# A Conformer block in a fused transformer kernel: pw1 units of one gate and one value chunk, depthwise taps on four engines, layer norm sums around the mean of the first chunk

## The chip, the cores and the metric

The kernel runs on one core of one Trainium2 chip. The metric is the device time of one execution in microseconds (us); lower is better. The engines of a core are TensorE (PE; its weight loads are listed as PEld), VectorE (DVE), ScalarE (ACT), GpSimd (POOL) and SyncE (SP), which here only issues DMAs. Each runs its own instruction stream in order, and waits on semaphores for the others.

## The reference

Four blocks run one after the other on x of shape (1, 512, 1024) in fp32: a gated convolution with an MLP, a mixer of attention and pooling with a feed-forward part, the Conformer block, and a second feed-forward part. The change touches the Conformer block alone:

```python
def causal_dwconv(x, w, b):                     # w: (31, 1024), one filter of 31 taps per channel
    y = lax.conv_general_dilated(x, w[:, None, :], window_strides=(1,), padding=[(30, 0)], ...)
    return y + b

def conformer_conv(h, w_pw1, dw_w, dw_b, ln_g, ln_b, w_pw2):
    a, g = jnp.split(h @ w_pw1, 2, axis=-1)     # w_pw1: (1024, 2048)
    u = a * jax.nn.sigmoid(g)
    u = causal_dwconv(u, dw_w, dw_b)
    u = jax.nn.silu(layer_norm(u, ln_g, ln_b))  # mean and variance over the 1024 channels
    return u @ w_pw2                            # (1024, 1024)
```

## The kernel before, in words

Activations lie with channels on the partitions: a chunk is 128 channels by 512 positions, and there are eight. Weights come in units of 256 columns. For each unit SP loads `RAW` (1 MB), ACT rounds it in two halves to `WH` (`hi_half`), DVE makes the remainder `WL` (`lo_half`), and PE runs `product`: for 8 chunks of the input and 2 output banks three matmuls (WH by XH, WH by XL, WL by XH), so 48 in all. Units are double buffered, and so are their banks: the product of unit u needs the lo halves of u and the emptied banks of u-2.

In the Conformer block, units alternate. A gate unit holds the gate columns of two chunks, a value unit the value columns of the same two. DVE copies the gates out of PSUM (L1044), ACT takes the sigmoid (L630), DVE multiplies the value banks by it into `UPAD` (L1047), a buffer with 30 zero columns ahead of each chunk. Then come 31 taps per chunk. A chunk's first 21 are done by DVE (`taps`, L1061 to L1069: even taps into `CV`, odd taps into `R`, one instruction of 128x512 each); the last 10 by PE, as matmuls with diagonal matrices `DG` that ACT builds (L640, L1310). For the last two chunks the split is 17 and 14. DVE adds the odd sum (L1071), the PE bank (L1074), and adds the chunk to the running sum `SQ` (L1078). On PE the order is product(2), taps of chunk 0, product(3), taps of chunk 1, and so on in a loop written with Fori; on DVE taps of a chunk and the window of the next unit alternate.

The layer norm follows in two passes: one matmul with ones over `SQ` gives the mean (L1157, `channel_sum`), DVE subtracts it from each chunk (L1096), ACT squares (L404), DVE sums the squares (L707), a second matmul gives the variance, ACT takes ln and exp (L412, L414). DVE scales (L1103), ACT does silu (L665) and rounds to `XH` (L668), DVE makes `XL` (L1109), and the first product of pw2 starts.

GpSimd does nothing in this block. Its one stretch of adds in the program is the windowed sums of the pooling mixer (L371).

## Time and profile before

| | |
|---|---|
| time, median of 3 runs | 1927.6 us (1927.34 to 1927.82) |
| the profiled execution: time, span | 1930.68 us, 1928.5 us |
| PE busy | 1758.4 us (91%) |
| DVE busy | 1133.4 us (59%) |
| ACT busy | 659.1 us (34%) |
| POOL busy | 21.1 us (1%) |
| mean granted TensorE clock | 0.945 of full speed |
| first matmul of pw1, first matmul of pw2 | 1304.93 us, 1497.12 us |

The share of an engine is its busy time over the whole span; the block that changes is a tenth of it and has to be read by itself. A time of an instruction in the rows is its own start to end; successive instructions of one engine overlap by some hundredths, so the spacing of two starts ("pitch") is what one more instruction costs. An fp32 matmul with a 128x512 operand is listed as two pieces.

### The profile page before, as it was taken

What the parts mean: (1) busy time and instruction counts of PE and PEld (TensorE: products, weight loads), DVE (VectorE), ACT (ScalarE), POOL (GpSimd) and SP (SyncE); (2) the same over time, 40 slices, a digit from 0 to 9 for tenths busy, and PEclk for the clock granted to TensorE, in tenths of its full rate; (3) what the DMA queues carried; (4) which work ended last, traced back from release to release, by engine and by line L of the source; (5) the groups of instructions that cost most, each with busy time, mean ns of one, the idle gap of its engine ahead of it and who ended that gap; (6) DMA issues with size and microseconds to landing.
All of it is one profiled execution on the core that took longest, in us unless ns stands there. A gap on an engine that the chain in (4) does not pass through costs nothing.

```text
span 1928.5 us, 22151 instructions
## 1 busy us (share of the span) xinstructions
PE 1758.4 (91%) x7628; PEld 1411.1 (73%) x7628; DVE 1133.4 (59%) x1740; ACT 659.1 (34%) x967; POOL 21.1 (1%) x52
## 2 busy tenths in 40 slices
...
DMA packets 172275, 176.00 MB, mean 91 GB/s; under 512 B 2984, under 2 KB 171180, under 8 KB 172220
## 3 DMA queue, kind: packets, MB, share of 16 engines
...
## 4 chain that ended last, share of the span: by engine, by line
PE 87%; DVE 7%; ACT 2%; issue 2%; DMA 1%; DVEq 0%; SPq 0%; ACTq 0%
PE PSUM L1137 25%; PE PSUM L1138 25%; PE PSUM L1139 25%; PE PSUM L1310 3%; DVE SQ L707 1%; PE PSUM L1263 1%; PE PSUM L1165 1%; PE PSUM L1157 1%; PE PSUM L1280 1%; DMA XROW<-in_x 1%; DVE X L756 1%; DMA ARAW<-in_ada_w 1%; PE PSUM L1204 1%; PE PSUM L1264 0%; DVE TA L729 0%
## 5 line engine op out<-in xcount | busy, mean ns | idle before, releaser
L1137 PE MATMUL PSUM<-XH,WH 128*128 128x512 f32 x1504 | 594.5, 395 | 24.4 <-DVE XL L738 11.4
L1138 PE MATMUL PSUM<-XL,WH 128*128 128x512 f32 x1504 | 589.7, 392 | 0.0
L1139 PE MATMUL PSUM<-XH,WL 128*128 128x512 f32 x1504 | 589.3, 392 | 0.0
L391 ACT ACTIVATE WH<-RAW 128x1024 fp32r<-128x1024 f32 x280 | 287.3, 1052 | 870.5 <-PE PSUM L1139 853.0
L1137 PEld LDWEIGHTS PSUM<-XH,WH 128*128 128x128 f32 x1504 | 285.4, 190 | 93.7 <-issue 34.1
L694 DVE TENSOR_TENSOR WL<-RAW,WH 128x1024 fp32r<-128x1024 f32 x280 | 335.5, 1222 | 8.3 <-ACT WH L391 8.3
L1138 PEld LDWEIGHTS PSUM<-XL,WH 128*128 128x128 f32 x1504 | 285.5, 190 | 61.0 <-issue 1.9
L1139 PEld LDWEIGHTS PSUM<-XH,WL 128*128 128x128 f32 x1504 | 285.1, 190 | 59.8
L1137 PE MATMUL PSUM<-HH,WH 128*128 128x512 f32 x672 | 264.2, 393 | 6.2 <-DVE HL L1016 5.8
L1138 PE MATMUL PSUM<-HL,WH 128*128 128x512 f32 x672 | 263.4, 392 | 0.0
L1139 PE MATMUL PSUM<-HH,WL 128*128 128x512 f32 x672 | 263.4, 392 | 0.0
L992 DVE COPY ZP<-PSUM 128x512 f32<-128x512 f32 x88 | 56.7, 687 | 168.9 <-PE PSUM L1139 168.9
L1137 PEld LDWEIGHTS PSUM<-HH,WH 128*128 128x128 f32 x672 | 127.4, 190 | 35.2 <-DVE WL L694 6.6
L1139 PEld LDWEIGHTS PSUM<-HH,WL 128*128 128x128 f32 x672 | 127.2, 189 | 26.8
L1138 PEld LDWEIGHTS PSUM<-HL,WH 128*128 128x128 f32 x672 | 127.3, 189 | 26.4
L767 DVE TENSOR_TENSOR X<-PSUM,X 128x512 f32<-128x512 f32 (+1 forms) x64 | 41.3, 686 | 177.1 <-PE PSUM L1139 177.1
L1003 DVE SCALAR_TENSOR_TENSOR TA<-ZP,VCOL,TA 128x512 f32<-128x512 f32 x176 | 120.2, 748 | 0.0
L1310 PE MATMUL PSUM<-UPAD,DG 128*128 (+1 forms) x176 | 78.3, 602 | 3.4 <-ACT DG L640 3.4
L1157 PE MATMUL PSUM<-SQ,ONES 128*128 128x512 f32 x20 | 19.2, 1057 | 65.6 <-DVE SQ L707 63.1
L876 DVE TENSOR_SCALAR TA<-PSUM 128x512 f32<-128x512 f32 x32 | 20.6, 686 | 86.9 <-PE PSUM L1139 86.9
L722 DVE SCALAR_TENSOR_TENSOR MACC<-ARAW,small,MACC 128x256 f32<-128x256 f32 x140 | 67.9, 485 | 5.0
L585 ACT ACTIVATE TA<-ZP,VCOL 128x512 f32<-128x512 f32 x88 | 66.7, 805 | 0.0
...
## 6 DMA issues: line engine op xcount, KB each, us to landing
RAW<-in_ffn_w_up SPq DMA_DIRECT2D x44, 1024.0 KB, 5.1
ARAW<-in_ada_w SPq DMA_DIRECT2D x24, 1024.0 KB, 5.2
RAW<-in_mlp_w_in SPq DMA_DIRECT2D x16, 1024.0 KB, 5.7
RAW<-in_mlp_w_out SPq DMA_DIRECT2D x16, 1024.0 KB, 5.3
RAW<-in_ffn_w_down SPq DMA_DIRECT2D x16, 1024.0 KB, 5.2
RAW<-in_sc_w_in SPq DMA_DIRECT2D x12, 1024.0 KB, 5.1
RAW<-in_odd_w_pw SPq DMA_DIRECT2D x12, 1024.0 KB, 5.3
RAW<-in_even_w_in SPq DMA_DIRECT2D x8, 1024.0 KB, 5.9
```

Of the source, the lines that this page charges most:

```text
L391: act.activation(WH[:, j, a:b, :], RAW[:, j, a:b, :], ACT.Copy).then_inc(s_hi, 1)
L585: act.activation(TA[:, c, :], ZP[:, c, 2:T + 2], ACT.Identity, scale=col(f"fw{layer}2", it * 2 + (half + 2 * first + c)), bias=col(f"fb{la ...
L694: tt(WL[:, j, a:b, :], RAW[:, j, a:b, :], WH[:, j, a:b, :].bitcast(F32), ALU.subtract).then_inc(s_lo, 1)
L722: stt(dst, w, s, dst, ALU.mult, ALU.add).then_inc(s_as if k < 7 else s_ad, 1)
L767: ins = dve.tensor_copy(d, src) if first else tt(d, src, d, ALU.add)
L992: dve.tensor_copy(ZP[:, c, 2:T + 2], banks(j, c)).then_inc(f_z, 1)
L1003: stt(TA[:, c, :], ZP[:, c, tap:tap + T], col(f"fw{layer}{tap}", it * 2 + (half + 2 * first + c)), TA[:, c, :], ALU.mult, ALU.add).then_in ...
L1137: pe.matmul(o, wh, mh[:, k, :], start=(k == 0), stop=False)
L1138: pe.matmul(o, wh, ml[:, k, :], start=False, stop=False)
L1139: mm = pe.matmul(o, wl, mh[:, k, :], start=False, stop=(k == kn - 1))
L1157: pe.matmul(PS_[:, ST_BANK, :], ONES[:, :], SQ[:, :], start=True, stop=True).then_inc(s_ss, 1)
L1310: mm = pe.matmul(PS_[:, 6 + c, :], DG[:, c, k, :], UPAD[:, ds(it * 2 + c, 1), tap:tap + T].rearrange("p a t -> p (a t)"), start=(k == 0), ...
```

## The change

A pw1 unit now holds 128 value columns and 128 gate columns of the same chunk, loaded by two DMAs of 512 KB. The sigmoid reads PSUM, so the gate copies go, and chunk n is ready after unit n. All loops over units are unrolled.

The 31 taps of chunk n are shared by `TAPS_PE`, `TAPS_ADD` and the rest. DVE keeps 18 (15 and 10 for the last two chunks), PE has 3 (6 and 12). Another 10 (9 for the last) are scaled by ACT, one instruction each, the first into `CP` and the others into a ring of 8 buffers `PRD`; POOL adds the ring into `CP`. PE's bank is copied into the ring too, and POOL adds it. DVE then has one add per chunk (`chunk`) in place of the PSUM add and the SQ add.

The layer norm takes both sums in one pass. The mean over the 128 channels of chunk 0 is subtracted from every chunk by one more matmul with a matrix of -1/128 (`MASK`), which goes into the tap bank. For each chunk ACT squares it and PE adds chunk and square with two matmuls with ones into two banks. After the last chunk the variance is mean square minus squared mean. The mean is subtracted by DVE for two chunks and by POOL for six.

```diff
-TAPS_PE = 10
-TAPS_PE_LAST = 14
+TAPS_PE = (3, 3, 3, 3, 3, 3, 6, 12)
+TAPS_ADD = (10, 10, 10, 10, 10, 10, 10, 9)
+TAPS_DVE = tuple(TAPS - a - b for a, b in zip(TAPS_PE, TAPS_ADD))
+RING = 8
...
+def scaled_tap(n, k):
+
+    return sum(TAPS_ADD[:n]) + n + k
+
+
+def added_tap(n, k):
+
+    return scaled_tap(n, k) - n - (1 if k >= 0 else 0)
...
+        DG = at("DG", 172.5, [P, 2, max(TAPS_PE), P])
+        CP = at("CP", 48, [P, 8, T])
+        PRD = at("PRD", 64, [P, RING, T])
...
-            with sp.Fori(0, 4) as it:
-                load(it * 2 + U_PW1, 0, pw1, it * UW + D)
-                load(it * 2 + (U_PW1 + 1), 1, pw1, it * P + it * P)
+            pw1 = pw1.rearrange("p k (h n) -> p k h n", h=2)
+            for n in range(DC):
+                sp.wait_ge(s_lo, (U_PW1 + n) * 2 - 2)
+                sp.dma_start(RAW[:, n % 2, :, 0:P], pw1[:, :, 0, n * P:n * P + P]).then_inc(s_raw[n % 2], 16)
+                sp.dma_start(RAW[:, n % 2, :, P:UW], pw1[:, :, 1, n * P:n * P + P]).then_inc(s_gate[n % 2], 16)
...
+            pool.wait_ge(a_s, 8 * (HEADS // 2))
+            pool.memset(MASK[:, :], -1.0 / P).then_inc(g_k, 1)
+            for n in range(DC):
+                if n:
+                    at_ = added_tap(n, -1)
+                    pool.wait_ge(g_p, scaled_tap(n, -1) + 1)
+                    pool.wait_ge(g_a, at_)
+                    pool.tensor_tensor(CP[:, n - 1, :], CP[:, n - 1, :], PRD[:, at_ % RING, :], ALU.add).then_inc(g_a, 1)
+                for k in range(1, TAPS_ADD[n]):
+                    at_ = added_tap(n, k)
+                    pool.wait_ge(g_p, scaled_tap(n, k) + 1)
+                    if at_:
+                        pool.wait_ge(g_a, at_)
+                    pool.tensor_tensor(CP[:, n, :], CP[:, n, :], PRD[:, at_ % RING, :], ALU.add).then_inc(g_a, 1)
+            pool.wait_ge(n_d, 2)
+            for c in range(2, DC):
+                pool.tensor_tensor(CV[:, c, :], CV[:, c, :], SQ[:, :], ALU.subtract).then_inc(n_p, 1)
...
-            def gate_unit(it):
-                u = it * 2 + U_PW1
-                hi_half(u + 2, 0, 0)
-                hi_half(u + 2, 0, 1)
-                for c in range(2):
-                    act.wait_ge(g_c, it * 2 + (c + 1))
-                    act.activation(TF[:, c, :], TA[:, c, :], ACT.Sigmoid).then_inc(g_s, 1)
...
-            def diagonals(it, c, n):
-
-                act.wait_ge(g_u, it * 2 + 2)
-                for k in range(n):
-                    act.activation(DG[:, c, k, :], IDENT[:, :], ACT.Copy,
-                                   scale=col("dw_w0", it * 2 + (8 * (TAPS - n + k) + c))).then_inc(g_d, 1)
+            def ring(at_):
+
+                if at_ >= RING:
+                    act.wait_ge(g_a, at_ - RING + 1)
+                return PRD[:, at_ % RING, :]
...
+            def square_chunk(n):
...
+                    act.wait_ge(g_z, 1)
+                if n >= 2:
+                    act.wait_ge(n_s, n - 1)
+                act.activation(TA[:, n % 2, :], CV[:, n, :] if n else CP[:, 0, :], ACT.Square).then_inc(n_q, 1)
...
+            for n in range(DC):
+                j = n % 2
+                act.wait_ge(s_mm, U_PW1 + n + 1)
+                if n >= 2:
+                    act.wait_ge(g_u, n - 1)
+                act.activation(TF[:, j, :], PS_[:, 2 * j + 1, :], ACT.Sigmoid).then_inc(g_s, 1)
+                hi_half(U_PW1 + n + 2, j, 0)
+                hi_half(U_PW1 + n + 2, j, 1)
+                if n >= 2:
+                    act.wait_ge(g_m, n - 1)
+                for k in range(TAPS_PE[n]):
+                    act.activation(DG[:, j, k, :], IDENT[:, :], ACT.Copy,
+                                   scale=col("dw_w0", 8 * (TAPS - TAPS_PE[n] + k) + n)).then_inc(g_d, 1)
+                if n:
+                    act.wait_ge(g_m, n)
+                    act.activation(ring(added_tap(n, -1)), PS_[:, 7 - j, :], ACT.Copy).then_inc(g_p, 1)
+                act.wait_ge(g_u, n + 1)
+                for k in range(TAPS_ADD[n]):
+                    tap = TAPS_DVE[n] + k
+                    dst = ring(added_tap(n, k)) if k else CP[:, n, :]
+                    act.activation(dst, UPAD[:, n, tap:tap + T], ACT.Copy, scale=col("dw_w0", 8 * tap + n)
+                                   ).then_inc(g_p, 1)
+                if n >= 2:
+                    square_chunk(n - 2)
...
-            act.wait_ge(s_ss, ST_MEAN + 1)
-            act.activation(R[:, :], PS_[:, ST_BANK, :], ACT.Copy, scale=1.0 / D).then_inc(n_m, 1)
...
-            for c in range(DC):
-                square(ST_VAR, c, CV[:, c, :])
-            rms(ST_VAR, 1.0 / D)
+            square_chunk(DC - 2)
+            square_chunk(DC - 1)
+            act.wait_ge(n_1, 1)
+            act.activation(TF[:, 0, :], PS_[:, ST_BANK, :], ACT.Square, scale=1.0 / D).then_inc(n_d, 1)
+            act.activation(SQ[:, :], PS_[:, ST_BANK, :], ACT.Copy, scale=1.0 / D).then_inc(n_d, 1)
+            act.wait_ge(n_v, 1)
+            act.activation(R[:, :], R[:, :], ACT.Ln, bias=sc_(S_EPS)).then_inc(n_l, 1)
+            act.wait_ge(n_l, 1)
+            act.activation(R[:, :], R[:, :], ACT.Exp, scale=-0.5).then_inc(n_r, 1)
...
+                if c >= 2:
+                    act.wait_ge(s_x, 48 + c - 1)
+                act.activation(TF[:, c % 2, :], CV[:, c, :] if c else CP[:, 0, :], ACT.Silu, scale=col("ln_g", c),
+                               bias=col("ln_b", c)).then_inc(n_a, 1)
...
-            def pw1_window(it, j):
...
-                for c in range(2):
-                    if j == 0:
-                        dve.tensor_copy(TA[:, c, :], banks(j, c)).then_inc(g_c, 1)
-                    else:
-                        dve.wait_ge(g_s, it * 2 + (c + 1))
-                        tt(UPAD[:, ds(it * 2 + c, 1), PADU:], PS_[:, 2 * j + c:2 * j + c + 1, :], TF[:, c:c + 1, :],
-                           ALU.mult).then_inc(g_u, 1)
-                dve.wait_ge(g_u if j else g_c, it * 2 + 2)
+            def pw1_window(n):
+
+                j = n % 2
+                dve.wait_ge(s_mm, U_PW1 + n + 1)
+                dve.wait_ge(g_s, n + 1)
+                tt(UPAD[:, n, PADU:], PS_[:, 2 * j, :], TF[:, j, :], ALU.mult).then_inc(g_u, 1)
...
-            def taps(it, c, done, n):
...
+            def taps(n, first, last):
...
                     if tap == 0:
-                        dve.tensor_scalar(dst, src, col("dw_w0", it * 2 + c), col("dw_b", it * 2 + c), ALU.mult,
-                                          ALU.add).then_inc(g_v, 1)
+                        dve.tensor_scalar(CV[:, n, :], src, w, col("dw_b", n), ALU.mult, ALU.add).then_inc(g_v, 1)
...
-                dve.wait_ge(g_v, done + n)
-                tt(dst, dst, odd, ALU.add).then_inc(g_o, 1)
-                dve.wait_ge(g_o, it * 2 + (c + 1))
-                dve.wait_ge(g_m, it * 2 + (c + 1))
-                tt(dst, PS_[:, 6 + c:7 + c, :], dst, ALU.add).then_inc(g_a, 1)
-                dve.wait_ge(g_a, it * 2 + (c + 1))
-                dve.wait_ge(s_sqa, it * 2 + (9 * ST_MEAN + 1 + c))
-                sq = SQ[:, :].rearrange("p (a t) -> p a t", a=1)
-                tt(sq, sq, dst, ALU.add).then_inc(s_sqa, 1)
...
+            def odd_taps(n):
+
+                dve.wait_ge(g_v, sum(TAPS_DVE[:n + 1]))
+                tt(CV[:, n, :], CV[:, n, :], R[:, :], ALU.add).then_inc(g_o, 1)
+
+            def chunk(n):
+
+                dve.wait_ge(g_o, n + 1)
+                dve.wait_ge(g_a, added_tap(n + 1, -1) + 1)
+                tt(CV[:, n, :], CV[:, n, :], CP[:, n, :], ALU.add).then_inc(g_x, 1)
...
+            for n in range(DC):
+                if n == 0:
+                    dve.wait_ge(s_zero, 5)
+                pw1_window(n)
+                if n == 2:
+                    dve.wait_ge(g_n, 1)
+                    tt(CP[:, 0, :], CV[:, 0, :], PS_[:, COL_BANK, :], ALU.add).then_inc(g_z, 1)
+                taps(n, 0, 8)
+                if n:
+                    chunk(n - 1)
+                taps(n, 8, TAPS_DVE[n])
+                odd_taps(n)
+            last = DC - 1
+            dve.wait_ge(g_o, DC)
+            dve.wait_ge(g_a, added_tap(last, TAPS_ADD[last]))
+            tt(CV[:, last, :], CV[:, last, :], CP[:, last, :], ALU.add).then_inc(g_o, 1)
+            dve.wait_ge(g_o, DC + 1)
+            dve.wait_ge(g_m, DC)
+            tt(CV[:, last, :], CV[:, last, :], PS_[:, 7, :], ALU.add).then_inc(g_x, 1)
...
+            dve.wait_ge(n_s, DC)
+            dve.wait_ge(n_d, 1)
+            stt(R[:, :], PS_[:, COL_BANK, :], 1.0 / D, TF[:, 0, :], ALU.mult, ALU.subtract).then_inc(n_v, 1)
...
-            dve.wait_ge(n_m, 1)
-            clear_sum(ST_VAR)
-            for c in range(DC):
-                tt(CV[:, c, :], CV[:, c, :], R[:, :], ALU.subtract).then_inc(s_xu, 1)
-                if c >= 1:
-                    add_square(ST_VAR, c - 1)
-            add_square(ST_VAR, DC - 1)
-            dve.wait_ge(s_r, ST_VAR + 1)
...
+            def normed(c):
+                dve.wait_ge(*((n_c, c + 1) if c < 2 else (n_p, c - 1)))
+                tt(chunk_(c), chunk_(c), R[:, :], ALU.mult).then_inc(n_t, 1)
...
             for c in range(2):
...
+                tt(chunk_(c), chunk_(c), SQ[:, :], ALU.subtract).then_inc(n_c, 1)
+            dve.wait_ge(n_r, 1)
...
-            def taps(it, c, first, n):
...
+            def taps(n):
+
+                first = sum(TAPS_PE[:n])
+                o = PS_[:, 6 + n % 2, :]
+                pe.wait_ge(g_u, n + 1)
+                if n >= 2:
+                    pe.wait_ge(g_p, scaled_tap(n - 1, -1) + 1)
...
+                if n:
+                    pe.wait_ge(g_x, 1)
+                    mm = pe.matmul(o, MASK[:, :], CV[:, 0, :], start=False, stop=True)
...
-            for j in range(2):
-                product(U_PW1 + j, j, XH, XL, 8, s_x, 40)
-            with pe.Fori(0, 3) as it:
-                for c in range(2):
-                    product(it * 2 + (U_PW1 + 2 + c), c, XH, XL, 8, s_x, 40)
-                    taps(it, c, it * (2 * TAPS_PE) + c * TAPS_PE, TAPS_PE)
-            for c in range(2):
-                taps(3, c, 6 * TAPS_PE + c * TAPS_PE_LAST, TAPS_PE_LAST)
-            channel_sum(ST_MEAN)
-            channel_sum(ST_VAR)
+            def sums(n):
+
+                pe.wait_ge(*((g_x, n + 1) if n else (g_z, 1)))
+                mm = pe.matmul(PS_[:, ST_BANK, :], ONES[:, :], CV[:, n, :] if n else CP[:, 0, :], start=(n == 0),
+                               stop=(n == DC - 1))
+                if n == DC - 1:
+                    mm.then_inc(n_1, 1)
+                pe.wait_ge(n_q, n + 1)
+                mm = pe.matmul(PS_[:, COL_BANK, :], ONES[:, :], TA[:, n % 2, :], start=(n == 0), stop=(n == DC - 1))
+                mm.then_inc(n_s, 1)
+
+            pe.wait_ge(g_k, 1)
+            for n in range(DC):
+                product(U_PW1 + n, n % 2, XH, XL, 8, s_x, 40)
+                if n:
+                    taps(n - 1)
+                if n == 2:
+                    pe.wait_ge(g_x, 1)
+                    pe.matmul(PS_[:, COL_BANK, :], MASK[:, :], CV[:, 0, :], start=True, stop=True).then_inc(g_n, 1)
+                if n >= 3:
+                    sums(n - 3)
+            sums(DC - 3)
+            taps(DC - 1)
+            sums(DC - 2)
+            sums(DC - 1)
```

How the instructions stand on the engines. First GpSimd, at the end of its program; PS and PA are buffers of the pooling mixer. Before:

```order
L371 TENSOR_TENSOR PA<-UP 128x527
L371 TENSOR_TENSOR PA<-PA 128x525
L371 TENSOR_TENSOR PA<-PA 128x521
L371 TENSOR_TENSOR PS<-PA 128x512
L377 TENSOR_SCALAR PS<-PS 128x1 x26
L100 UNCONDITIONAL_BRANCH
```

and now, with the ring adds (L411), the adds of PE's bank (L405) and the subtraction of the mean (L414):

```order
L394 TENSOR_SCALAR PS<-PS 128x1 x26
L399 MEMSET MASK 128x128
L411 TENSOR_TENSOR CP<-CP,PRD 128x512 x9
L405 TENSOR_TENSOR CP<-CP,PRD 128x512
L411 TENSOR_TENSOR CP<-CP,PRD 128x512 x9
```

Chunks 1 to 6 repeat the last two rows; chunk 7 has eight adds and the six subtractions follow. There are 78 adds in the block where there was none.

Then VectorE at the end of a chunk in the loop, from its last tap through the window of the next unit to the next first tap. Before (a gate unit follows; `REGISTER_ALU` and `ISA` are the loop's address arithmetic):

```order
L1069 SCALAR_TENSOR_TENSOR CV<-UPAD,VCOL,CV 128x512
L1070 REGISTER_ALU
L1071 TENSOR_TENSOR CV<-CV,R 128x512
L1072 REGISTER_ALU
L1074 TENSOR_TENSOR CV<-PSUM,CV 128x512
L1076 REGISTER_ALU
L1078 TENSOR_TENSOR SQ<-SQ,CV 128x512
L1041 ISA
L1044 COPY TA<-PSUM 128x512 x2
L1049 REGISTER_ALU
L1050 COPY small<-small 128x1
```

and now, at the same place:

```order
L1113 SCALAR_TENSOR_TENSOR R<-UPAD,VCOL,R 128x512
L1118 TENSOR_TENSOR CV<-CV,R 128x512
L1095 TENSOR_TENSOR UPAD<-PSUM,TF 128x512
L1097 COPY small<-small 128x1
L746 TENSOR_TENSOR WL<-RAW,WH 128x1024 x2
L1107 TENSOR_SCALAR CV<-UPAD,VCOL 128x512
```

The PSUM add and the SQ add are gone from here; one add of `CP` (L1124) stands after the eighth tap of the next chunk.

Last TensorE behind the last pw1 product. Before, the taps of chunks 6 and 7 (28 matmuls) and two single sums stood there. Now:

```order
L1370 MATMUL PSUM<-UPAD,DG 128x512 x6
L1374 MATMUL PSUM<-CV,MASK 128x512
L1380 MATMUL PSUM<-CV,ONES 128x512
L1385 MATMUL PSUM<-TA,ONES 128x512
L1380 MATMUL PSUM<-CV,ONES 128x512
L1385 MATMUL PSUM<-TA,ONES 128x512
L1370 MATMUL PSUM<-UPAD,DG 128x512 x12
L1374 MATMUL PSUM<-CV,MASK 128x512
L1380 MATMUL PSUM<-CV,ONES 128x512
L1385 MATMUL PSUM<-TA,ONES 128x512
```

The two pairs between the taps of chunk 6 and those of chunk 7 are the sums of chunks 4 and 5; the second matmul of a pair reads a square that ACT writes in `TA`.

## Rows read from the trace of the kernel before

**Rows 1.** The page: busy times, and the chain that ended last by engine.

```profile
PE 1758.4 (91%) x7628; PEld 1411.1 (73%) x7628; DVE 1133.4 (59%) x1740; ACT 659.1 (34%) x967; POOL 21.1 (1%) x52
...
PE 87%; DVE 7%; ACT 2%; issue 2%; DMA 1%; DVEq 0%; SPq 0%; ACTq 0%
```

**Rows 2.** The chain in order of time: start us, us, what; the block.

```profile
1359.24 8.59 PE PSUM L1310 x20
1378.75 8.59 PE PSUM L1310 x20
...
1449.20 13.84 PE PSUM L1310 x28
...
1477.57 1.14 PE PSUM L1157 x2
...
1490.00 2.09 PE PSUM L1157 x2
```

**Rows 3.** Windows: stretch, us, then busy us of PE, PEld, DVE, ACT, POOL.

```profile
1359.00:1378.50 19.50, 19.50 (x70) 12.78 (x69) 19.22 (x30) 5.05 (x12) 0.00 (x0) 1.00 0.17 54
```

**Rows 4.** Timeline of DVE: start us, us, then line, tiles [idle before].

```profile
1318.03 1.29 DVE L1044 COPY TA<-PSUM 128x512 f32<-128x512 f32 x2 [0.67 <-PE PSUM L1139]
...
1447.34 1.28 DVE L1047 TENSOR_TENSOR UPAD<-PSUM,TF 128x512 f32 x2
...
1451.06 0.54 DVE L1061 TENSOR_SCALAR CV<-UPAD,VCOL 128x512 f32<-128x512 f32 x1
...
1451.91 0.75 DVE L1069 SCALAR_TENSOR_TENSOR CV<-UPAD,VCOL,CV 128x512 f32<-128x512 f32 x1
...
1461.97 0.69 DVE L1071 TENSOR_TENSOR CV<-CV,R 128x512 f32<-128x512 f32 x1
...
1476.10 0.69 DVE L1074 TENSOR_TENSOR CV<-PSUM,CV 128x512 f32<-128x512 f32 x1
```

**Rows 5.** Timeline of POOL in the pooling mixer, two inputs each.

```profile
780.09 1.37 POOL L371 TENSOR_TENSOR PS<-PA 128x512 f32<-128x512 f32 x1
781.53 1.39 POOL L371 TENSOR_TENSOR PA<-UP 128x527 f32<-128x527 f32 x1
...
784.47 1.37 POOL L371 TENSOR_TENSOR PS<-PA 128x512 f32<-128x512 f32 x1
785.92 1.06 POOL L371 TENSOR_TENSOR PA<-UP 128x527 f32<-128x527 f32 x1
```

**Rows 6.** Timeline of DVE in the same stretch.

```profile
779.01 1.54 DVE L948 SCALAR_TENSOR_TENSOR QS<-QK,small,SQT 64x512 f32 x1
780.48 1.52 DVE L950 SCALAR_TENSOR_TENSOR KS<-QK,VCOL,SQT 64x512 f32 x1
...
784.86 0.28 DVE L956 TENSOR_REDUCE small<-PSUM 128x1 f32<-128x128 f32 x1
```

**Rows 7.** Timeline of DVE at the same two lines, with POOL idle.

```profile
802.74 0.74 DVE L948 SCALAR_TENSOR_TENSOR QS<-QK,small,SQT 64x512 f32 x1 [0.15 <-issue]
803.41 0.74 DVE L950 SCALAR_TENSOR_TENSOR KS<-QK,VCOL,SQT 64x512 f32 x1
```

**Rows 8.** Timeline of ACT from the mean to pw2.

```profile
1480.57 1.23 ACT L404 ACTIVATE TF<-CV 128x512 f32<-128x512 f32 x2 [0.91 <-DVE CV L1096]
...
1492.11 0.69 ACT L412 ACTIVATE R<-PSUM,small 128x512 f32<-128x512 f32 x1 [2.90 <-PE PSUM L1157]
1492.83 0.63 ACT L414 ACTIVATE R<-R 128x512 f32<-128x512 f32 x1
```

**Rows 9.** Timeline of PE: the first matmul of pw2.

```profile
1497.12 0.76 PE L1137 MATMUL PSUM<-XH,WH 128*128 128x512 f32 x1 [5.04 <-DVE XL L1109]
```

**Rows 10.** DMA issues: tile, KB each, median us to landing.

```profile
RAW<-in_odd_w_pw SPq DMA_DIRECT2D x12, 1024.0 KB, 5.3
...
FRAW<-in_even_w_in SPq DMA_DIRECT2D x1, 512.0 KB, 6.8
```

More of the change, by code:

```diff
@@ L90, in window_mods @@
     return range(first, first + (2 if u % 3 == 0 else 1))
-def squares(stat):
-    return stat if stat <= ST_MEAN else stat - 1
+def scaled_tap(n, k):
+    return sum(TAPS_ADD[:n]) + n + k
+def added_tap(n, k):
+    return scaled_tap(n, k) - n - (1 if k >= 0 else 0)
 def program(nc, i, out):
@@ L194, in program @@
         a_ot, a_h = sem("attn_out_turned"), sem("attn_out_hi")
-        g_c, g_s, g_u, g_v, g_o, g_d, g_m, g_a = (sem("conf_" + x) for x in
-                                             ("gate", "sigmoid", "input", "tap", "odd_taps_added", "diagonals",
-                                              "taps_pe", "taps_added"))
-        n_m, n_c, n_t, n_a, n_y, n_h = (sem("ln_" + x) for x in ("mean", "centred", "scaled", "silu", "y", "hi"))
+        g_s, g_u, g_v, g_o, g_d, g_m = (sem("conf_" + x) for x in
+                                        ("sigmoid", "input", "tap", "odd_taps_added", "diagonals", "taps_pe"))
+        g_p, g_a, g_x, g_z, g_n, g_k = (sem("conf_" + x) for x in
+                                        ("scaled_taps", "scaled_taps_added", "chunk", "first_chunk_centred",
+                                         "first_chunk_mean", "minus_mean_weights"))
+        n_q, n_s, n_1 = (sem("ln_" + x) for x in ("square", "sums", "last_sum"))
+        n_d, n_v, n_l, n_r = (sem("ln_" + x) for x in ("mean", "variance", "ln", "rsqrt"))
+        n_c, n_p, n_t, n_a, n_h = (sem("ln_" + x) for x in
+                                   ("centred", "centred_by_pool", "scaled", "silu", "hi"))
         s_zero = sem("pads_cleared")
@@ L1054, in taps @@
-            def taps(it, c, done, n):
-                dst = CV[:, ds(it * 2 + c, 1), :]
-                odd = R[:, :].rearrange("p (a t) -> p a t", a=1)
-                for tap in range(n):
-                    src = UPAD[:, ds(it * 2 + c, 1), tap:tap + T]
+            def pw1_window(n):
[3 more added lines that the diff above has]
+                tt(UPAD[:, n, PADU:], PS_[:, 2 * j, :], TF[:, j, :], ALU.mult).then_inc(g_u, 1)
+                dve.wait_ge(g_u, n + 1)
+                dve.tensor_copy(sc_(S_DUMP), sc_(S_EPS)).then_inc(s_ev, 1)
+                lo_half(U_PW1 + n + 2, j, 0)
+                lo_half(U_PW1 + n + 2, j, 1)
@@ L1060, in taps @@
+            def taps(n, first, last):
+                done = sum(TAPS_DVE[:n])
+                for tap in range(first, last):
+                    src, w = UPAD[:, n, tap:tap + T], col("dw_w0", 8 * tap + n)
                     if tap == 0:
-                        dve.tensor_scalar(dst, src, col("dw_w0", it * 2 + c), col("dw_b", it * 2 + c), ALU.mult,
-                                          ALU.add).then_inc(g_v, 1)
+                        dve.tensor_scalar(CV[:, n, :], src, w, col("dw_b", n), ALU.mult, ALU.add).then_inc(g_v, 1)
@@ L1063, in taps @@
                     elif tap == 1:
-                        dve.tensor_scalar(odd, src, col("dw_w0", it * 2 + (8 * tap + c)), None, ALU.mult
-                                          ).then_inc(g_v, 1)
+                        dve.tensor_scalar(R[:, :], src, w, None, ALU.mult).then_inc(g_v, 1)
                     else:
                         dve.wait_ge(g_v, done + (tap - 1))
-                        acc = odd if tap % 2 else dst
-                        stt(acc, src, col("dw_w0", it * 2 + (8 * tap + c)), acc, ALU.mult, ALU.add).then_inc(g_v, 1)
@@ L1093, in _ @@
[L1093 to L1103 removed]
+                        acc = R[:, :] if tap % 2 else CV[:, n, :]
```

66 lines of the change are left out of this document (20 added, 46 removed).

## The prediction

> **What bounds the kernel now.** I read the page first: TensorE is busy 91% of the span and 87% of the chain that ended last [rows 1]. The change touches only the Conformer block, so the rest of the reading is of its stretch, from the first pw1 matmul at 1304.9 to the first of pw2 at 1497.1 [rows 9], 192.2 us. The chain in order of time shows the loop: two tap groups start 19.51 us apart, 8.59 of it are 20 pieces, that is 10 tap matmuls at 0.859, so a product costs 10.92 [rows 2]. The window of one such period shows DVE busy 19.22 of 19.50 too, and POOL not at all [rows 3]. So PE and DVE are both full in the loop; taking taps from one alone would give nothing. Behind the loop stands a serial tail: DVE's last add of a PE bank starts at 1476.10 [rows 4], pw2 starts at 1497.12 [rows 9]: 20.3 us from the end of that add, of which PE works 3.2 [rows 2].
>
> **The change part by part.** PE: taps fall from 88 to 36 matmuls, and 8 matmuls for the mean of chunk 0 and 16 sums are added. A unit in the loop costs 10.92 + 3 taps + 1 mean + 2 sums = 10.92 + 6 x 0.859 = 16.07 instead of 19.51.
>
> DVE: the window from its first UPAD product to the first tap took 3.72 with two products of 0.64; one is left: 3.08. From the first tap of chunk 7 to the add of the odd sum 17 taps took 10.91, a tap 0.67 [rows 4]. So 18 taps are 11.58, 15 are 9.57, 10 are 6.22. Two adds per chunk at 0.75 with their waits remain. A chunk is 3.08 + 11.58 + 1.5 = 16.16. By itself DVE is then level with PE, and both save some 3.4 us per unit. The gate copies (8 of 0.64) go as well.
>
> ACT: scaled taps at 0.60 each (two squares took 1.23 [rows 8]), 10 per chunk, with a bank copy, a sigmoid, a square and the halves it already does: below 12 us per chunk, hidden. SP issues two DMAs of 512 KB for one of 1 MB. A 512 KB load with 512-byte runs took 6.8 us against 5.3 for the 1 MB one [rows 10]; even two in a row, 13.6, fit in a chunk's 16, and the load runs one chunk ahead. I take 0.
>
> POOL: 78 adds of 128x512 with both inputs in SBUF. Its time is not the trouble: while DVE was busy beside it the starts of its adds were 1.44 apart [rows 5], so 10 take 14.5 of a chunk's time. What they do to DVE is. Beside these adds four DVE instructions with two SBUF inputs started 779.01 to 784.86, 1.46 apart [rows 6]. The same two lines with POOL idle start 0.67 apart [rows 7]. Each took 1.5 instead of 0.74, and the two engines went in step, one instruction each per 1.46. So a POOL add cost DVE 1.46 - 0.67 = 0.79; I take 0.80 (the rows bear 0.70 to 0.85, since POOL's own pitch is 1.44 and DVE's varies by a tenth). The taps are of this kind (`UPAD` and `CV`, or `UPAD` and `R`), and so are the lo halves and the adds of `R` and `CP`. Only the UPAD product, which reads PSUM, is not, about 3% of a chunk. Moving a tap from DVE to ACT and POOL thus frees 0.67 and takes 0.80.
>
> The Trainium skill has a rule for this ("SBUF — State Buffer", section "Who interferes with whom"): a DVE instruction with two SBUF inputs and a GpSimd one that reads SBUF exclude each other. The trace agrees with the exclusion (1.5 against 0.74 us). The page holds the lock for the whole instruction; the price by that is the third rival.
>
> The sum, on the profiled execution's clock. Product 0 ended just before 1318.03 [rows 4]. Sigmoid 0.65, UPAD product 0.7 and the lo halves put the first tap at 1322.0. DVE alone: chunk 0 without window and chunk add 12.33, five chunks of 16.16 are 80.80, the centring of chunk 0 0.75, chunk 6 with 15 taps 14.15. So the window of chunk 7 opens at 1430.0. Until then POOL has made 70 adds; 70 x 0.80 x 0.97 = 54.3 more: 1484.3. PE needs 16 of a chunk's 24 us and waits for UPAD each time.
>
> From there PE's order decides. The square of chunk 5 is the last thing ACT does for chunk 7, after 9 scaled taps; PE's sum of it stands ahead of the taps of chunk 7 and holds them up. UPAD product 0.7, nine scaled taps 5.4, square 0.6, its matmul 1.7 at the lower clock, then 12 taps and the mean 11.2, and 1.4 for the clock: 21.0. (After 3.4 us of idle 28 pieces took 13.84 [rows 2] instead of 28 x 0.43 = 12.0, so coming back costs up to 1.8.) DVE's own work there, 3.08 + 6.22 + 0.75 + 0.75 and 8 adds at 0.80, is 17.2, just below; a wait of DVE on PE takes the place of DVE's load. The bank is added at 1505.3 to 1506.1.
>
> The tail: square 0.7, matmul 1.9 (between 1.14 and 2.09 [rows 2]), variance on DVE 0.75, ln 0.72, exp 0.66, and from there as before: exp ended at 1493.46 [rows 8], pw2 started 3.66 later [rows 9]. Sum 8.4, against 20.3: 11.9 saved. GpSimd's six subtractions run under the table load and the first silu. So pw2 starts at 1514.5, 17.4 us later than the 1497.1 of before. Behind it nothing changes. The profiled execution took 1930.68; with the change 1948.1. The median of the runs is 3.1 lower, 1927.6, so the forecast is 1945.0.
>
> **The rivals.** First, the adds don't disturb DVE (price 0). For it: these DVE instructions ran on 64 partitions, and there are only four in a row. Against it: nothing else was different at those lines. Then chunk 7's window opens at 1430.0; PE, at 16.07 per unit behind product 1, has ended product 7 by 1422; the square of chunk 5 arrives at 1436.7, its sum and the last 13 matmuls end at 1448.8, the add 0.8, the tail at the full clock 7.7: 1457.3. That is 39.8 less, 1887.8. This is the other side: the block is faster as soon as the price of an add is below the point where 1430.0 + 68 x price + 21.0 + 0.8 + 8.4 = 1497.1, that is 0.54.
>
> Second, a partial price, 0.2 to 0.54, say 0.4, if DVE often gets two taps in between two adds, since its taps follow each other without a gap. 27.2 in place of 54.3: 1918. The rows speak against it: they are back to back as well, and POOL had each turn.
>
> Third, the whole of a POOL instruction is lost to DVE. Undisturbed it took 1.06 [rows 5]; 70 x 1.06 x 0.97 = 72.0, that is 17.7 more: 1962.7. The 1.46 of rows 6 contain a DVE instruction as well, which leaves less. The page named above gives this case its rule, the instruction's full length; the trace shows 0.79.
>
> Fourth, PE's waits of 7 us per chunk keep its clock at the lower level all through: 32 us for a unit instead of 16.07, more than DVE's 24; some 45 us more, 1990. Against it: in the rows the clock came back after each wait.
>
> **How the numbers follow.** This kernel's measurement tells 0.2% from no change, 3.9 us: 1923.7 to 1931.5. The forecast's mechanism has 0.66; its range is 1936 to 1951, from a price of 0.70 to 0.85 (-7, +3.4) and 2 us either way for the turn at chunk 7 and the tail. Price 0: 0.13. Partial: 0.12, of which 0.03 within 0.2%. Whole instruction: 0.06. Low clock or another wait on top: 0.03. So faster 0.22, within 0.2% 0.04, slower 0.74. The range for 8 in 10 holds the forecast's, most of the upper part of the partial case and part of the third: 1908 to 1957.
>
> **What would show it.** In the profile after: DVE taps of 1.4 to 1.6 us and not 0.75 while POOL adds, in step with POOL; UPAD products 24 us apart in the middle of the block; PE waiting for UPAD (DVE), some 6 us per unit, with a granted clock below that of before; the taps of chunk 7 on PE waiting for the sum of ACT's square; the tail 8 to 9 us. Wrong if the taps stay at 0.75 beside POOL's adds: then the UPAD products are 16 us apart and the kernel is about 40 us faster.

## The result and the profile after

The changed kernel takes 1966.27 us (median of 4 runs, 1963.03 to 1966.59) against 1927.57 of the kernel before on the same chip (1927.34 to 1927.82): ratio 1.0193, 95% interval 1.0181 to 1.0205. It is 1.9% slower. The forecast was slower too, but at 1945.0, and the range 1908 to 1957 does not hold the time. The profiled execution took 1966.38 us, span 1964.6, mean granted clock 0.932.

First the page of the changed kernel, beside [rows 1]:

```profile
PE 1749.2 (89%) x7568; PEld 1405.4 (72%) x7568; DVE 1181.6 (60%) x1684; ACT 694.5 (35%) x1000; POOL 151.1 (8%) x137
...
L411 POOL TENSOR_TENSOR CP<-CP,PRD 128x512 f32<-128x512 f32 x71 | 109.2, 1538 | 529.7 <-ACT PRD L698 520.5
```

DVE has 56 instructions fewer than before and is busy 48 us longer. The windows of the middle of the block and of its end show which engine is full (columns as in [rows 3]):

```profile
1323.00:1444.00 121.00, 91.64 (x317) 61.56 (x315) 120.73 (x108) 49.58 (x85) 76.50 (x50) 0.87 0.16 44
1444.00:1503.00 59.00, 31.41 (x80) 16.95 (x80) 58.79 (x57) 28.09 (x54) 32.80 (x21) 0.74 0.11 36
```

DVE has no gap, PE has. The timeline of DVE for one unit, which answers to [rows 4]:

```profile
1422.41 0.68 DVE L1095 TENSOR_TENSOR UPAD<-PSUM,TF 128x512 f32<-128x512 f32 x1
...
1425.46 1.50 DVE L1107 TENSOR_SCALAR CV<-UPAD,VCOL 128x512 f32<-128x512 f32 x1
...
1428.30 1.76 DVE L1113 SCALAR_TENSOR_TENSOR CV<-UPAD,VCOL,CV 128x512 f32<-128x512 f32 x1
1429.98 1.77 DVE L1113 SCALAR_TENSOR_TENSOR R<-UPAD,VCOL,R 128x512 f32<-128x512 f32 x1
1431.67 1.78 DVE L1113 SCALAR_TENSOR_TENSOR CV<-UPAD,VCOL,CV 128x512 f32<-128x512 f32 x1
...
1441.86 0.74 DVE L1113 SCALAR_TENSOR_TENSOR R<-UPAD,VCOL,R 128x512 f32<-128x512 f32 x1
1442.52 0.74 DVE L1113 SCALAR_TENSOR_TENSOR CV<-UPAD,VCOL,CV 128x512 f32<-128x512 f32 x1
...
1448.54 0.68 DVE L1095 TENSOR_TENSOR UPAD<-PSUM,TF 128x512 f32<-128x512 f32 x1
```

and of POOL in the same stretch:

```profile
1424.54 15.15 POOL L411 TENSOR_TENSOR CP<-CP,PRD 128x512 f32<-128x512 f32 x9 [9.29 <-ACT PRD L698]
1439.83 1.56 POOL L405 TENSOR_TENSOR CP<-CP,PRD 128x512 f32<-128x512 f32 x1
```

While POOL makes its ten additions, 1424.54 to 1441.39, a tap starts every 1.69 us; from the moment it stops, every 0.66. So an addition costs DVE 1.03 us, and the windows (the `UPAD` products, L1095) are 26.13 us apart, where the prediction had 24. The first two taps of a chunk, `TENSOR_SCALAR` with a single SBUF source, are held up as well: they take 1.50 us here, and 0.54 and 0.48 with POOL idle (run 4). The waits, from 1300 to 1545 (us in total, times, longest), show ACT and PE waiting for DVE's `UPAD` product, and PE once, for 11.1 us, for ACT's square:

```profile
ACT CP L698 <- DVE UPAD L1095: 91.3, 7, 15.7
...
PE PSUM L1370 <- DVE UPAD L1095: 28.1, 5, 7.3
...
PE PSUM L1385 <- ACT TA L675: 11.6, 2, 11.1
```

The end of the block on PE and on DVE:

```profile
1505.59 2.08 PE L1385 MATMUL PSUM<-TA,ONES 128*128 128x512 f32 x2 [11.06 <-ACT TA L675]
1507.46 11.77 PE L1370 MATMUL PSUM<-UPAD,DG 128*128 128x512 f32 x24
...
1532.50 0.76 PE L1193 MATMUL PSUM<-XH,WH 128*128 128x512 f32 x1 [8.99 <-DVE XL L1165]
```

```profile
1498.68 0.68 DVE L1095 TENSOR_TENSOR UPAD<-PSUM,TF 128x512 f32<-128x512 f32 x1
...
1517.36 0.69 DVE L1141 TENSOR_TENSOR CV<-CV,CP 128x512 f32<-128x512 f32 x1
1520.19 0.69 DVE L1144 TENSOR_TENSOR CV<-CV,PSUM 128x512 f32<-128x512 f32 x1 [2.14 <-PE PSUM L1374]
1523.55 0.69 DVE L1148 SCALAR_TENSOR_TENSOR R<-PSUM,TF 128x512 f32<-128x512 f32 x1 [2.67 <-PE PSUM L1385]
...
1527.26 1.74 DVE L1155 TENSOR_TENSOR CP<-CP,R 128x512 f32<-128x512 f32 x1
...
1530.61 1.75 DVE L1165 TENSOR_TENSOR XL<-TF,XH 128x512 fp32r<-128x512 f32 x1
```

The block starts at 1304.49 and pw2 at 1532.50 (1497.12 before [rows 9]): 228.0 us instead of 192.2. Those 35.8 us are the whole difference of the two profiled executions (35.7).

### The profile page after: what moved, and what is told of

Its sections match the earlier page's. It is cut to its first block, busy times and chain, and to the rows that moved or that the text cites. A ratio compares the mean times of both kernels' runs of the same rounds, so it can differ in the third digit from the quotient of the medians.

```text
span 1964.6 us, 21644 instructions
## 1 busy us (share of the span) xinstructions
PE 1749.2 (89%) x7568; PEld 1405.4 (72%) x7568; DVE 1181.6 (60%) x1684; ACT 694.5 (35%) x1000; POOL 151.1 (8%) x137
## 4 chain that ended last, share of the span: by engine, by line
PE 79%; DVE 14%; issue 3%; ACT 2%; DMA 1%; DVEq 0%; SPq 0%; ACTq 0%
PE PSUM L1193 24%; PE PSUM L1194 23%; PE PSUM L1195 23%; DVE R L1113 3%; DVE CV L1113 3%; PE PSUM L1319 1%; DVE SQ L759 1%; PE PSUM L1221 1%; DVE WL L746 1%; PE PSUM L1213 1%; PE PSUM L1336 1%; DMA XROW<-in_x 1%; DVE X L808 1%; PE PSUM L1370 1%; DMA ARAW<-in_ada_w 1%
## 5 line engine op out<-in xcount | busy, mean ns | idle before, releaser
L411 POOL TENSOR_TENSOR CP<-CP,PRD 128x512 f32<-128x512 f32 x71 | 109.2, 1538 | 529.7 <-ACT PRD L698 520.5
L1113 DVE SCALAR_TENSOR_TENSOR CV<-UPAD,VCOL,CV 128x512 f32<-128x512 f32 x59 | 75.5, 1280 | 0.0
L1113 DVE SCALAR_TENSOR_TENSOR R<-UPAD,VCOL,R 128x512 f32<-128x512 f32 x58 | 70.6, 1218 | 0.0
```

What stands on the lines that cost most here:

```text
L411: pool.tensor_tensor(CP[:, n, :], CP[:, n, :], PRD[:, at_ % RING, :], ALU.add).then_inc(g_a, 1)
L1113: stt(acc, src, w, acc, ALU.mult, ALU.add).then_inc(g_v, 1)
```

## The experiments

Where only one time is given, the kernel ran once; the others are medians of 4 runs. Runs 1 to 4 share a chip, and so do 5 to 8, 9 to 12, and 13 and 14. The kernel before stood at 1928.7, 1928.6, 1928.2 and 1927.5 us on these (the last a single time), so medians can be compared across them to about 1 us. Single times of one kernel lie up to 3.6 us apart (1963.03 to 1966.59 for the changed kernel), so a single time bears no smaller difference. Runs 1, 2, 3, 5, 6, 13 and 14 leave out the sum of the scaled taps or half of it and serve for the time alone; where an edit changes the additions, it is made in both lines, L411 and L405, and one of them is shown.

**1. GpSimd writes only.** One run.

```
-  pool.tensor_tensor(CP[:, n, :], CP[:, n, :], PRD[:, at_ % RING, :], ALU.add)
+  pool.memset(CP[:, n, :], 0.0)
```

> The changed kernel with each of POOL's 78 adds replaced by a POOL memset of the same 128x512 tile (the sum of the scaled taps is left out); waits and order are unchanged. Theory, POOL's reads shut DVE out: a memset reads nothing, so DVE's taps return from 1.69 to 0.66 apart, UPAD products from 26.1 to 16.2 us apart, pw2's first matmul comes 60 to 70 us earlier in the block, total 1895 to 1907 us. Rival, any POOL instruction holds DVE up for its own length: the memset is shorter than an add, by the 128x128 and 128x64 memsets (0.204 and 0.151 us) about 0.5 us, so 0.3 to 0.5 us of DVE are lost per memset and the total is 1925 to 1940 us. Rival, the time is lost on the waits between ACT, POOL and DVE and not on a port: taps as slow as now, total near 1960 us.

1897.73 us, inside the expected 1895 to 1907. POOL, then DVE beside it:

```profile
1431.46 5.28 POOL L411 MEMSET CP<- 128x512 f32 x8 [1.88 <-ACT PRD L698]
```

```profile
1429.36 0.68 DVE L1095 TENSOR_TENSOR UPAD<-PSUM,TF 128x512 f32<-128x512 f32 x1
...
1432.41 0.54 DVE L1107 TENSOR_SCALAR CV<-UPAD,VCOL 128x512 f32<-128x512 f32 x1
1432.87 0.83 DVE L1109 TENSOR_SCALAR R<-UPAD,VCOL 128x512 f32<-128x512 f32 x1
1433.62 0.73 DVE L1113 SCALAR_TENSOR_TENSOR CV<-UPAD,VCOL,CV 128x512 f32<-128x512 f32 x1
1434.27 0.74 DVE L1113 SCALAR_TENSOR_TENSOR R<-UPAD,VCOL,R 128x512 f32<-128x512 f32 x1
```

The taps are 0.66 us apart beside GpSimd, so the rival in which any GpSimd instruction holds DVE up for its length is refuted. The 68.5 us to the changed kernel come with the additions' reading and their length; this run doesn't part the two. This is also the test of the first rival's branch: the window of chunk 7 at 1429.4, where the prediction has 1430.0.

**2. Half of the columns.** `CP[:, n, 0:256]` and the like in both additions. One run.

> The changed kernel with POOL's 78 adds cut to the first 256 of 512 columns (half of the sum is left out). If the price of an add to DVE is its streaming, it falls from 1.03 to about half, 0.5 us, with a fixed part of up to 0.15 us: a DVE tap beside an add starts 1.2 to 1.3 us after the last one, UPAD products about 21.5 us apart, total 1925 to 1937 us. If it is a fixed cost per instruction (handing over the port), taps stay 1.69 apart and the total stays at 1966 us.

1927.91 us:

```profile
1405.93 1.21 DVE L1113 SCALAR_TENSOR_TENSOR R<-UPAD,VCOL,R 128x512 f32<-128x512 f32 x1
1407.06 1.21 DVE L1113 SCALAR_TENSOR_TENSOR CV<-UPAD,VCOL,CV 128x512 f32<-128x512 f32 x1
```

The taps are 1.14 apart over the block, a price of 0.48 instead of 1.03. The price goes with the columns and has hardly a fixed part.

**3. Shifted inputs of one tensor.** One run.

```
+  pool.tensor_tensor(CP[:, n, :], UPAD[:, n, 0:T], UPAD[:, n, 1:T + 1], ALU.add)
```

> The changed kernel with POOL's 78 adds reading two shifted stretches of one tensor (UPAD) and writing another, as its adds in the pooling mixer do, in place of CP and the ring in place (the sum is left out). It asks why an add costs DVE 1.03 us here and cost 0.79 in the trace of before. If the form of POOL's operands makes the difference, taps beside adds start 1.46 us apart, UPAD products about 24 us apart, and the total is about 1948 us. If it is DVE's side (128 partitions instead of 64), nothing changes: 1.69 us, 1966 us.

1946.50 us:

```profile
1415.38 1.53 DVE L1113 SCALAR_TENSOR_TENSOR CV<-UPAD,VCOL,CV 128x512 f32<-128x512 f32 x1
1416.83 1.52 DVE L1113 SCALAR_TENSOR_TENSOR R<-UPAD,VCOL,R 128x512 f32<-128x512 f32 x1
```

1.45 apart, a price of 0.79: the rows of the pooling mixer come back, and with them almost exactly the 1945.0 of the forecast. Same operation, same columns, same number; only the operands differ. DVE's side (64 partitions in [rows 6], 128 here) is thereby cleared too.

**4. The same block with the taps split between PE and DVE.** ACT and POOL scale and add nothing; the units, the one-pass norm and POOL's six subtractions stay. 4 runs.

```
+TAPS_PE = (8, 8, 8, 8, 8, 8, 12, 13)      # DVE has the rest
+  tt(CV[:, n, :], CV[:, n, :], PS_[:, 6 + n % 2, :], ALU.add)    # chunk(n), bank read by DVE
```

> The changed kernel without the taps of ACT and POOL: PE has 8 of a chunk's 31 taps (12 and 13 for the last two), DVE the rest, and DVE adds PE's bank. The units of one chunk, the one pass for the layer norm and POOL's six subtractions stay. Theory: with nobody on the shared port DVE's taps are 0.66 us apart, a chunk takes DVE 3.08 + 15.5 + 1.5 = 20.1 and PE 20.4 us, the UPAD product of chunk 7 starts about 152 us after the block's start and pw2 some 180 us after it, against 192.2 before and 228.0 now: total 1914 to 1920 us. Rival, the rest of the change costs by itself (24 more fp32 matmuls on PE, the order of the sums): 1928 us or more.

1916.35 us (1915.92 to 1916.83), ratio to before 0.9937 (0.9921 to 0.9954), as expected. So the rest of the change is worth having; what loses is the share of ACT and POOL.

**5 and 6. In place or not, ring or not.** One run each.

```
+  pool.tensor_tensor(CP[:, n, :], UPAD[:, n, 0:T], PRD[:, at_ % RING, :], ALU.add)    # 5
+  pool.tensor_tensor(CP[:, n, :], CP[:, n, :], UPAD[:, n, 1:T + 1], ALU.add)          # 6
```

> GpSimd's 71 additions here write CP, but read UPAD[0:512] and the ring slot, so they are no longer in place; as many, as large, with the same waits (the sum of the scaled taps is left out of the output). The shifted additions (UPAD and UPAD one element on, into CP) cost VectorE 0.785 us apiece and lasted 1.30 us beside it, those of the changed kernel 1.03 and 1.54. Theory A, the in-place destination makes the difference: here 1.30 us an addition, taps 1.45 us apart, UPAD products 23.7 us apart, total 1946. Theory B, two operands from two distinct tensors make it: 1.54 us, taps 1.69 us apart, UPAD products 26.1 apart, total 1966. Theory C, it is reading the ring slot (as B here; the next run tells them apart).

> GpSimd's 71 additions are CP<-CP,UPAD (in place, the second operand one element into UPAD in place of the ring slot; the sum of the scaled taps is left out of the output). Theory A (in place costs): taps 1.69 us apart beside them, 1.54 us an addition, total 1966. Theory B (two distinct tensors): the same 1.69 and 1966. Theory C (reading the ring slot): taps 1.45 apart, 1.30 us an addition, total 1946. A against B is told by the run before.

1957.74 and 1957.75 us, which fits none of the three theories. The timeline says why: in each, dear and cheap chunks alternate. Run 5, a tap of chunk 4 and one of chunk 5:

```profile
1429.32 1.77 DVE L1113 SCALAR_TENSOR_TENSOR CV<-UPAD,VCOL,CV 128x512 f32<-128x512 f32 x1
...
1448.32 1.57 DVE L1113 SCALAR_TENSOR_TENSOR CV<-UPAD,VCOL,CV 128x512 f32<-128x512 f32 x1
```

In run 5 the even chunks are dear (1.69 apart), the odd ones cheap (1.50); in run 6 the other way round. A chunk of `UPAD` is 2168 bytes, 8 more than a multiple of 16; `CP` and the ring step by 2048. So the second operand lies, modulo 16, this far ahead of the first: run 5, 0 (even) and 8 (odd); run 6, 4 and 12. The dear ones are 0 and 12. In the changed kernel it is 0 for every chunk. In place or not doesn't decide (dear chunks in both), and neither does reading the ring (cheap chunks in run 5).

**7. The turn at chunk 7.** One run. `taps(DC - 1)` ahead of `sums(DC - 3)` on PE.

> The changed kernel with the two sums of chunk 5 behind the taps of chunk 7 on TensorE instead of ahead of them. Theory (the turn was priced rightly as a step): the first tap of chunk 7 starts at the UPAD product of chunk 7 instead of 8.8 us after it; TensorE's bank is then no longer last, but VectorE's own last addition at 1517.4 is, so only 2.1 to 2.7 us go of the total: 1963.7 to 1964.3, against 1966.4. Rival (the lower clock after the wait eats it, or the sums of chunk 5 come last in the tail and delay its sums by 2 us): 1966 to 1967.

1961.48 us, 4.8 less and below the expected 1963.7 to 1964.3. From the window of chunk 7 (1497.05) to pw2 (1528.18) are 31.1 us, 33.8 in the changed kernel: 2.7 less, as expected. 1.7 of the rest lie ahead of the block already (its first window is at 1316.7 instead of 1318.4), which one run cannot put down to the edit.

**8. The last subtractions on DVE**, on top of 4. 4 runs.

```
-  pool.tensor_tensor(CV[:, c, :], CV[:, c, :], SQ[:, :], ALU.subtract)      # c = 2..7
+  tt(chunk_(c), chunk_(c), SQ[:, :], ALU.subtract)                          # on DVE, one chunk ahead
```

> The kernel with the taps split between TensorE and VectorE (1916.35 us), with GpSimd's six subtractions of the mean at the end done by VectorE. Theory (a GpSimd two-operand instruction costs VectorE more than it saves): its 1.52 to 1.75-us instructions there become 0.68, six are added at 0.61; from the start of the statistics (L1103 at 1474.08 there) to the last XL (1493.17) 19.1 us become 15 to 16, since ScalarE's pair of 1.42 us per chunk comes to set the pace; total 1912.5 to 1913.5. Rival (the six subtractions are worth having on GpSimd, VectorE becomes the bound): 1916 to 1918.

1914.17 us (1912.59 to 1915.17). DVE's last statistics instruction and the first matmul of pw2, in run 4 and then here:

```profile
1474.08 0.69 DVE L1103 SCALAR_TENSOR_TENSOR R<-PSUM,TF 128x512 f32<-128x512 f32 x1 [2.67 <-PE PSUM L1340]
```

```profile
1483.03 0.77 PE L1148 MATMUL PSUM<-XH,WH 128*128 128x512 f32 x1 [8.99 <-DVE XL L1120]
```

```profile
1476.39 0.69 DVE L1100 SCALAR_TENSOR_TENSOR R<-PSUM,TF 128x512 f32<-128x512 f32 x1 [2.68 <-PE PSUM L1343]
```

```profile
1482.16 0.77 PE L1151 MATMUL PSUM<-XH,WH 128*128 128x512 f32 x1 [5.80 <-DVE XL L1122]
```

pw2 starts 5.8 us behind it instead of 8.95: 3.2 gained at the head. The total moves by 2.2, a little less than expected. (The two profiled executions differ by 0.8 only: in the second everything from the block's first window on, 1317.46 instead of 1315.14, comes 2.3 later, before the edit can act.) The last `XL` comes 16.8 us behind instead of 19.1 (expected 15 to 16): DVE, with three instructions per chunk at 0.60, sets the pace of 1.81 us, not ACT with 1.42. That part of the expectation was wrong.

**9. Balanced end**, on top of 8. 4 runs. `TAPS_PE = (8, 8, 8, 8, 8, 8, 10, 11)`, and the turn of 7.

> The split between TensorE and VectorE with VectorE's own subtractions (1914.17 us), with 10 and 11 taps of chunks 6 and 7 on TensorE instead of 12 and 13, and the sums of chunk 5 behind the taps of chunk 7. Theory (the end of the block waits for TensorE's bank, VectorE idles 7.41 us ahead of its addition): VectorE takes 2 taps more in chunk 6 and 2 in chunk 7 at 0.66 us (+2.7), TensorE loses 4 at 0.86 and the two sums ahead of them at 1.72 (-5.2); both end within 1 us of each other, the wait falls from 7.4 us to under 2, the last addition comes 4.5 to 5 us sooner: total 1909 to 1910. Rival (the sums of chunk 5 come back on the path behind the taps, or VectorE's later product of chunk 7 holds TensorE up): 1912 to 1914.

1909.59 us (1909.39 to 1911.04), ratio to before 0.9906 (0.9889 to 0.9922). The wait of DVE on PE's last bank:

```profile
1473.03 0.69 DVE L1081 TENSOR_TENSOR CV<-CV,PSUM 128x512 f32<-128x512 f32 x1 [7.41 <-PE PSUM L1332]
```

```profile
1465.90 0.69 DVE L1081 TENSOR_TENSOR CV<-CV,PSUM 128x512 f32<-128x512 f32 x1 [0.39 <-PE PSUM L1332]
```

(run 8, then this one.) Not all of it is kept: with the sums of chunk 5 behind the taps, DVE's statistics start 5.1 us behind this addition instead of 3.4. This is the best version, 18.6 us better than before.

**10 to 12. The ring moved by 4, 8 and 12 bytes.** 7 slots instead of 8 to make room, nothing else; 10 in 4 runs, the others one run each.

```
+RING = 7
+  PRD[:, ds(at_ % RING * T + RING_OFF, T)]        # RING_OFF = 1, 2, 3 elements
```

> The changed kernel with the ring of scaled taps begun 4 bytes further on (and 7 slots instead of 8 to make room). In the two runs before, whose additions read UPAD (2168 bytes a chunk), taps were 1.50 or 1.69 us apart by the chunk: 1.69 where the second operand lay 0 or 12 bytes ahead of the first modulo 16, 1.50 where 4 or 8; in the changed kernel it is 0 everywhere. Theory D (the place of one operand against the other modulo 16 sets how long the addition holds VectorE up): 4 bytes give 1.50 us apart in every chunk, UPAD products 24.2 us apart, total 1948 to 1950. Rival E (it is the tensor that is read, or in place, not the place modulo 16): 1.69 and 1966.

> As the run before with the ring 8 bytes further on. Theory D: 1.50 us apart, total 1948 to 1950. Rival E: 1966. Rival F (only an odd number of elements helps): 1966 here, 1949 at 4 bytes.

> As before with the ring 12 bytes further on; also the control for the ring of 7 slots. Theory D: taps 1.69 us apart as with 0 bytes, total 1966. Rival F (any odd number of elements): 1.50, 1949. If 7 slots alone cost something it shows here as more than 1967.

1950.66 (1949.95 to 1951.90), 1951.38 and 1963.85 us; the first two lie 0.7 and 1.4 us above the expected 1948 to 1950, the last 2 below 1966. A tap beside the additions at 4, 8 and 12 bytes, all chunks alike:

```profile
1419.44 1.58 DVE L1114 SCALAR_TENSOR_TENSOR CV<-UPAD,VCOL,CV 128x512 f32<-128x512 f32 x1
1420.94 1.57 DVE L1114 SCALAR_TENSOR_TENSOR R<-UPAD,VCOL,R 128x512 f32<-128x512 f32 x1
```

```profile
1418.90 1.58 DVE L1114 SCALAR_TENSOR_TENSOR CV<-UPAD,VCOL,CV 128x512 f32<-128x512 f32 x1
1420.40 1.58 DVE L1114 SCALAR_TENSOR_TENSOR R<-UPAD,VCOL,R 128x512 f32<-128x512 f32 x1
```

```profile
1425.76 1.76 DVE L1114 SCALAR_TENSOR_TENSOR CV<-UPAD,VCOL,CV 128x512 f32<-128x512 f32 x1
1427.44 1.77 DVE L1114 SCALAR_TENSOR_TENSOR R<-UPAD,VCOL,R 128x512 f32<-128x512 f32 x1
```

1.50, 1.50 and 1.68 apart. The control at 12 bytes stays within 2.4 us of the changed kernel, inside the spread of single times, so 7 slots cost nothing that could be seen. One element's shift of a buffer, with the same instructions, gives back 15.6 us against the changed kernel, 13.2 against that control. That it is the distance, and not the place of the second operand alone, rests on the odd chunks of run 5: there the second operand starts at 0 modulo 16, as in the changed kernel, the first at 8, and they are cheap. The additions themselves, as shortest, median and longest in ns, in the changed kernel and with the ring 4 bytes on:

```profile
L411 POOL TENSOR_TENSOR CP<-CP,PRD x71: 1262/1539/2164, 1322.3 to 1512.6; 128x512 f32<-128x512 f32 x71
```

```profile
L412 POOL TENSOR_TENSOR CP<-CP,PRD x71: 1089/1356/1960, 1321.4 to 1497.3; 128x512 f32<-128x512 f32 x71
```

**13 and 14. Two operands in one tensor, at the dear distances.** One run each: `UPAD[:, n, 0:T]` with `UPAD[:, n, 4:T + 4]`, and `UPAD[:, n, 1:T + 1]` with `UPAD[:, n, 0:T]`.

> GpSimd's 71 additions read UPAD and UPAD four elements (16 bytes) on, into CP (the sum of the scaled taps is left out of the output); the earlier such run had one element between them. Theory D as it stands (the distance of the operands modulo 16 decides, wherever they are; 16 counts as 0): taps 1.69 us apart beside them, UPAD products 26.1 apart, total 1964 to 1966. Theory G (operands that overlap in one tensor are cheap at any distance, the distance decides only between two tensors; that is how the pooling mixer's additions of [rows 5], whose operands lie 4 to 16 bytes apart in one tensor, came to be cheap): 1.45 us, 23.7 us, total 1945 to 1947.

> As the run before, with UPAD one element on as the first operand and UPAD as the second (the second 4 bytes behind the first, 12 modulo 16; the sum of the scaled taps is left out of the output). Theory D: 1.69 us apart, total 1964 to 1966. Theory G: 1.45 us, total 1945 to 1947.

1947.26 and 1948.34 us (expected 1945 to 1947 by theory G), the taps 1.45 and 1.44 apart in every chunk. Two taps of run 13:

```profile
1417.52 1.52 DVE L1113 SCALAR_TENSOR_TENSOR R<-UPAD,VCOL,R 128x512 f32<-128x512 f32 x1
1418.97 1.52 DVE L1113 SCALAR_TENSOR_TENSOR CV<-UPAD,VCOL,CV 128x512 f32<-128x512 f32 x1
```

Operands that overlap in one tensor are cheap at all three distances tried; the distance decides between operands in two tensors. Two places of one tensor that don't overlap were not tried. The pooling mixer reads one tensor at two overlapping places, which is the cheap form.

## Why the prediction was right in direction and wrong in size

The chain of its own steps, from the start of the block:

| step | predicted | measured |
|---|---|---|
| window of chunk 7 | +179.4 | +194.2 |
| from there to the start of the add of the last bank | 21.0 | 21.5 |
| that add | 0.8 | 0.7 |
| from its end to pw2 | 8.4 | 11.6 |
| pw2 behind the start of the block | 209.6 | 228.0 |

- **The failed term is the price of an addition, 0.80 us, with its bounds 0.70 to 0.85.** It measured 1.03. 70 x 0.23 x 0.97 = 15.6 us against the 14.8 missing in the first line. The prediction took the price from four instructions beside the pooling mixer [rows 5, 6] as that of "an addition of 128x512 with both inputs in SBUF". It is the price of such an addition on overlapping operands of one tensor (run 3: 0.79; 13 and 14: 0.79 and 0.78); `CP` and the ring, at a distance of 0 modulo 16 bytes, cost 1.03, and 0.84 at 4 or 8 (10, 11). [Rows 5] name the tiles (`PS<-PA`), so the other form was there to be seen, but no row of before gave its price. The bound of 0.85 came from the scatter of a single form; the third rival's 1.06 should have been the upper bound. The right price alone puts the forecast at 1960.6, outside the range of 1908 to 1957.
- **DVE without the additions: right.** The window of chunk 7 without the price was put at 1430.0; run 1 has 1429.4. The taps go back to 0.66 when POOL stops, and the factor 70 x 0.97 holds: ten additions at 1.03 make the unit of 16.16 one of 26.15, measured 26.13.
- **The turn at chunk 7: right by mechanism and size.** 21.0 against 21.5, PE waiting 11.06 us for the square; run 7 took 2.7 us of it out.
- **The tail: its mechanism was missed.** "GpSimd's six subtractions run under the table load and the first silu": they do, but hold DVE up while they run, 1.51 to 1.75 us instead of 0.68 for six of its instructions. 3.2 us, the same that run 8 gives back. The prediction had the rule and a price for it and did not apply it there.
- **Behind the block, the DMAs, the clock: right.** The halves of 512 KB landed after 4.7 us (the prediction took 6.8, from another load) and nothing in the block waited for them; the clock came back after each wait (0.87 in the middle, 0.74 at the end, and not at the lower level all through), so no fourth rival.
- **The measurement's own part:** 3.1 us were taken off for before's profiled execution, which lay above its median; the changed kernel's lay on its median. 18.3 us of error between the profiled executions became 21.3 between the medians.
- **The rivals.** Price 0 is refuted for additions, but its branch was tested by run 1: 1897.7 where 1887.8 stood. The window was right, the turn 22.0 instead of 18.8 and the tail 11.6 instead of 7.7. The third rival's number, 1962.7, came near for a wrong reason: its 1.06 is the length of the mixer's addition. The Trainium skill ("SBUF — State Buffer", "Who interferes with whom") says that VectorE with two SBUF inputs contends with GpSimd's reads and not with its writes, which run 1 bears out. The same page of the Trainium skill ("SBUF: two separate sides") lets whichever of the two starts first hold the shared ports for its whole instruction. That would make the price 1.26 here, the shortest addition; measured is 1.03, so the measurement decides. In all three forms the price lies 0.23 to 0.25 us below the shortest addition: 1.03 of 1.26, 0.84 of 1.09, 0.79 of 1.04 (run 3).

The runs lie near a straight line, so nothing else of size is at work: 1897.7 at a price of 0, 1927.9 at 0.48, 1946.5 at 0.79, 1950.7 at 0.84, 1966.3 at 1.03, that is 62 to 67 us of total per us of price, counted from run 1, where the prediction has 68 (70 x 0.97). In run 1 PE is full in the middle of the block too, and its turn and tail are 7 us longer than in the branch; so it lies some us above the line that the others make.

Open: why 0 and 12 bytes are dear and 4 and 8 cheap, and whether the distance or the direction of the operands matters for other forms; only these were run.
